# Whole score blocks in the inversion of the recurrent stage, with the level masks in VectorE's operation on each product

### Which function is being tuned?

```python
def wkv_scan(state0, r, w, k, v, kk, a, reverse):
    # S <- S diag(w) - (S kk)(kk*a)^T + v k^T, y = S r;  state0 (B, H, N, N), inputs (B, T, H, N)
    def step(S, inp):
        r_t, w_t, k_t, v_t, kk_t, a_t = inp
        sa = jnp.einsum('bhij,bhj->bhi', S, kk_t)
        S = (S * w_t[:, :, None, :] - sa[..., None] * (kk_t * a_t)[:, :, None, :]
             + v_t[..., None] * k_t[:, :, None, :])
        return S, jnp.einsum('bhij,bhj->bhi', S, r_t)
    s_final, ys = lax.scan(step, state0, xs, reverse=reverse)

def rwkv_mixer(u, uc, ...):
    ...
    for (dec, kd, a), (dec_c, kd_c, a_c), rev in zip(dirs, dirs_c, (False, True)):
        s_ctx, y_c = wkv_scan(s0, rc, dec_c, kd_c, vc, kkc, a_c, rev)
        _, y = wkv_scan(s_ctx, r, dec, kd, v, kk, a, rev)
```

### What was edited?

GpSimd no longer makes the blocks of each level. It adds the identity to the masked scores of a group once (`add_diagonal`), and all products of the inversion take the whole I + L. The constant masks become the identity minus the level's blocks, and VectorE's operation on a product, which was a subtraction from the identity or an addition to it, becomes a multiplication by that mask. The waits of the levels are counted per group. The first steps of two groups of the next round, and VectorE's operations on them, move into the end of the scan; the scores move to earlier steps of it. The values are turned once per head pair, ahead of the first round, and the products with them get their own place beside the last level, where VectorE copies them. One of the three copies `neg_w` goes from ScalarE to VectorE, the placing of the decay on the diagonal (`trans`) from VectorE to GpSimd, and the exponentials and feature products change their order.

```diff
-        step_lo = [at(f"step_lo{i}", [P, UNITS, CH], R_W + k * TOK) for i, k in ((1, 4), (2, 5), (3, 6), (4, 7))]
...
-            BANK_X, BANK_XT = (4, 2, 6), (5, 3, 7)
+            BANK_X, BANK_XT = (2, 6, 4), (3, 7, 5)
...
-            def step_blocks(pool, r, li, g):
-                mask = masks[:, d, 5:6, :] if li == 0 else masks[:, 1 - d, 5 + li:6 + li, :]
+            def add_diagonal(pool, r, g):
+                eye = K_["ident2"][:, 0:CH].rearrange("p (a b) -> p a b", a=1).broadcast_to([P, UG, CH])
                 pool.wait_ge(wkv_masked.sem, wkv_masked.at(r * NTT + 2 * g + 2))
-                pool.tensor_tensor(step_lo[li][:, of_group(g), :], sc[:, of_group(g), 0, :], mask.broadcast_to([P, UG, CH]),
-                                   ALU.mult).then_inc(lo_masked.sem, 1)
+                pool.tensor_tensor(sc[:, of_group(g), 0, :], sc[:, of_group(g), 0, :], eye, ALU.add).then_inc(diag_ready.sem, 1)
...
-                                mm = pe.matmul(in_bank(BANK_X[g])[hr(1 - b), i, :], step_lo[li][hr(b), n, :], x_inv[hr(b), n, :],
+                                mm = pe.matmul(in_bank(BANK_X[g])[hr(1 - b), i, :], sc[hr(b), n, 0, :], x_inv[hr(b), n, :],
                                                start=True, stop=True)
...
+                    def values_product(r, g):
+                        pe.wait_ge(xt_ready[g].sem, xt_ready[g].at((r + 1) * PER_GROUP))
+                        for i, n in enumerate(units(g)):
+                            for b in range(2):
+                                mm = pe.matmul(ps[hr(b), BANK_XT[g], (UG + i) * CH:(UG + i + 1) * CH], sc[hr(b), n, 2, :],
+                                               v_rw[ROUNDS[r][0]][hr(b), n // 2, hr(n % 2)], start=True, stop=True)
+                        mm.then_inc(mv_ready.sem, 1)
...
-                        for g in range(GROUPS):
-                            first_step(r, g)
+                        first_step(r, 2)
+                        block_product(r, 0, 0)
+                        block_product(r, 0, 1)
                         if r >= 1:
                             pe.wait_ge(round_done.sem, round_done.at(r))
...
                             low_rank(r + 1, 0, slots[0])
+                        block_product(r, 0, 2)
...
-                        SCORES_AT = {2: 0, 3: 1, 5: 2, 6: 3, 8: 4, 9: 5}
+                        SCORES_AT = {2: 0, 3: 1, 4: 2, 5: 3, 6: 4, 7: 5}
+                        FIRST_AT = {9: 0, 10: 1}
...
+                            if more and i in FIRST_AT:
+                                first_step(r + 1, FIRST_AT[i])
...
-                        for g in range(GROUPS):
-                            act.wait_ge(w_ready.sem, w_ready.at(GROUPS * r + g + 1))
-                            act.activation(neg_w[:, of_group(g), :], ps[:, 2 + g, :].rearrange("p (a b) -> p a b", b=P),
-                                           ACT.Copy, scale=-1.0).then_inc(w_copied.sem, 1)
+                        w_out(r, 0)
+                        if more:
+                            decay_before(r + 1)
+                        w_out(r, 2)
...
-                        dve.tensor_tensor(lx[:, of_group(g), :], eye, in_bank(BANK_X[g]), ALU.subtract).then_inc(t_ready.sem, 1)
+                        dve.tensor_tensor(lx[:, of_group(g), :], level_mask(r, li + 1), in_bank(BANK_X[g]),
+                                          ALU.mult).then_inc(t_ready[g].sem, 1)
...
-                        for g in range(GROUPS):
-                            for li in range(LEVELS):
-                                step_blocks(pool, r, li, g)
+                        for g in range(GROUPS):
+                            add_diagonal(pool, r, g)
+                        place_decay(pool, r)
...
-        M.append(np.stack([strict, incl, strict, incl, -1.0 * lv[0], -1.0 * lv[0].T] + lv[1:]))
+        M.append(np.stack([strict, incl, strict, incl, np.eye(CH) - lv[0], np.eye(CH) - lv[0].T] + [np.eye(CH) - q for q in lv[1:]]))
```

More of the change, by code:

```diff
@@ L1651, in build_trunk @@
         neg_w = at("neg_w", [P, UNITS, P], R_W + 8 * TOK)
-        step_lo = [at(f"step_lo{i}", [P, UNITS, CH], R_W + k * TOK) for i, k in ((1, 4), (2, 5), (3, 6), (4, 7))]
-        step_lo.insert(0, at("step_lo0", [P, UNITS, CH], R_G + 3 * TOK))
-        v_rw = at("v_rw", [P, NTT, P], R_W + 10 * TOK)
+        v_rw = [at(f"v_rw{i}", [P, NTT, P], R_W + k * TOK) for i, k in enumerate((10, 5))]
         f = [at(f"f{i}", [P, NT], R_N + (KD + k) * TOK) for i, k in enumerate((0, 1, 4, 5, 6, 7))]
         f.append(tmp("f6", [P, NT]))
-        step_lo.append(tmp("step_lo5", [P, UNITS, CH]))
         y_sum = [at(f"y_sum{i}", [P, NT], R_N + (2 + i) * TOK) for i in range(2)]
@@ L1673, in build_trunk @@
         wkv_scores, wkv_masked = sem("wkv_scores"), sem("wkv_masked")
-        lx_ready, t_ready, step_ready = sem("lx_ready"), sem("t_ready"), sem("inv_step")
-        x_ready, xt_ready, lo_masked = sem("x_ready"), sem("xt_ready"), sem("step_blocks_masked")
+        lx_ready, step_ready = sem("lx_ready"), sem("inv_step")
+        x_ready, xt_ready, t_ready = ([sem(f"{n}{g}") for g in range(3)] for n in ("x_ready", "xt_ready", "t_ready"))
+        diag_ready, inverted = sem("scores_with_diagonal"), sem("inverted")
+        decay_placed = sem("decay_placed")
         end_copied = sem("ends_copied")
@@ L1740, in feature_products @@
                 link(eng.tensor_tensor(f[1][:, :], f[1][:, :], u[:, K_OF + hp, :], ALU.mult))
+                eng.wait_ge(exps_out.sem, exps_out.at(5 * r + 1))
+                eng.tensor_tensor(rho, rho, u[:, R_OF + hp, Q], ALU.mult)
+                eng.wait_ge(exps_out.sem, exps_out.at(5 * r + 2))
+                link(eng.tensor_tensor(bk[:, 1, :], bk[:, 0, :], f[1][:, :], ALU.mult))
+                eng.tensor_tensor(bk[:, 0, :], bk[:, 0, :], f[2][:, :], ALU.mult)
+                eng.wait_ge(exps_out.sem, exps_out.at(5 * r + 3))
+                eng.tensor_tensor(ar[:, 0, :], ar[:, 0, :], kk_n[:, hp, :], ALU.mult).then_inc(features.sem, 1)
                 if d == 0:
@@ L1782, in first_features @@
-                dve.tensor_tensor(bk[:, 0, :], bk[:, 0, :], f[2][:, :], ALU.mult).then_inc(features.sem, 1)
+                dve.tensor_tensor(ar[:, 0, :], ar[:, 0, :], kk_n[:, 0, :], ALU.mult).then_inc(features.sem, 1)
                 dve.wait_ge(rsq_ready.sem, rsq_ready.at(2))
                 dve.tensor_tensor(kk_n[:, 1, :], kk_n[:, 1, :], y_sum[1][:, :], ALU.mult).then_inc(kk_raw.sem, 1)
-            def blocks_until(r, li, g):
-                return r * BLOCKS + (li * GROUPS + g if r == 0 else g * LEVELS + li) + 1
@@ new lines, in place_decay @@
+            def place_decay(pool, r):
+                i2 = K_["ident2"][:, 0:CH].rearrange("p (a b) -> p a b", a=1).broadcast_to([P, NCH, CH])
+                cd = chunk_decay[:, r % 2, :].rearrange("p (a b) -> p a b", b=1).broadcast_to([P, NCH, CH])
+                pool.wait_ge(exps_out.sem, exps_out.at(5 * r + 5))
+                if r >= 1:
+                    pool.wait_ge(state_ready.sem, state_ready.at(r * NCH))
+                pool.tensor_tensor(trans[:, :, :], i2, cd, ALU.mult).then_inc(decay_placed.sem, 1)
@@ L1804, in first_ends, with values_done, nat_done @@
                 link(pool.tensor_copy(kd_sum[0][:, :], f[1][:, :]))
-                step_blocks(pool, 0, 0, 0)
+                for g in range(GROUPS):
+                    add_diagonal(pool, 0, g)
                 pool.wait_ge(exps_out.sem, exps_out.at(4))
                 link(pool.tensor_tensor(bk_end[:, 1, :], bk_end[:, 0, :], f[1][:, :], ALU.mult))
-                for g in range(1, GROUPS):
-                    step_blocks(pool, 0, 0, g)
-                for g in range(GROUPS):
-                    step_blocks(pool, 0, 1, g)
                 pool.tensor_tensor(bk_end[:, 0, :], bk_end[:, 0, :], f[2][:, :], ALU.mult).then_inc(features_end.sem, 1)
-                for li in range(2, LEVELS):
-                    for g in range(GROUPS):
-                        step_blocks(pool, 0, li, g)
-            TURNED = [(1, 0, 2, 3) if d == 0 else (1, 2, 3) for _, d in ROUNDS]
-            turns_before = [sum(len(x) for x in TURNED[0:r]) for r in range(len(ROUNDS) + 1)]
-            def turn_done(r, i):
[L1821 to L1826, removed]
+                place_decay(pool, 0)
+            def turn_done(r, i):
+                return nat_turned.sem, nat_turned.at(2 + 3 * r + i)
+            def values_done(hp):
+                return nat_copied.sem, nat_copied.at(hp + 1)
+            def nat_done(r):
+                return nat_copied.sem, nat_copied.at(2 + r + 1)
             def score_bank(tt):
@@ L1883, in spans_of, with decay_through, growth, decay_before @@
                         return (f[4], f[3], f[5]) if ROUNDS[r][1] == 0 else (f[5], f[6], f[4])
-                    def decays_to(r):
-                        before, through, _ = spans_of(r)
+                    def decay_through(r):
+                        act.wait_ge(exps_in.sem, exps_in.at(r + 1))
```

(165 more changed lines are left out.)

67 lines of the change are left out of this document (27 added, 40 removed).

### Where does the old version spend its time?

How to read it: one execution, slowest core, us unless ns; L and a number is a source line. 1 busy time by engine, 2 the same in 40 slices (tenths; PEclk the granted TensorE clock), 3 DMA queues, 4 the chain that set the end, 5 groups by cost and what they waited for, 6 DMA issues and landing times. The chain is left out here.

```text
span 3414.1 us, 67095 instructions
## 1 busy us (share of the span) xinstructions
PE 3246.4 (95%) x28066; PEld 2771.1 (81%) x28066; DVE 1818.7 (53%) x2653; ACT 1166.7 (34%) x1855; POOL 515.7 (15%) x424
## 2 busy tenths in 40 slices
PE   6999999999988899999999999999999978899998
PEld 5888888886657778888888888888895767689897
DVE  4552554665675555543554553554565765555353
ACT  3331222225664333321222331222225653344231
POOL 2000002001607510000002000001102556220000
PEclk9999999999989999999999999999999998999999
DMA  5331221441000012222221232222342000023232
GB/s 203 94 103 60 92 97 63 137 158 65 2 17 4 4 56 80 92 96 76 92 86 56 92 97 82 86 92 74 113 132 78 2 19 3 28 86 95 90 92 92
DMA packets 68289, 263.64 MB, mean 77 GB/s; under 512 B 7552, under 2 KB 8704, under 8 KB 67456
## 3 DMA queue, kind: packets, MB, share of 16 engines
q1 hardware_dynamic: 67664, 256.95, 23.1%
q10 hardware_dynamic: 432, 3.88, 0.3%
HBM read 258.70 MB, written 2.10 MB: 76 GB/s over the span
## 5 line engine op out<-in xcount | busy, mean ns | idle before, releaser
L240 PE MATMUL ps<-hn_hi,w_hi 128*128 128x512 f32 (+1 forms) x3520 | 864.9, 327 | 17.7 <-DVE hn_lo L457 6.1
L240 PE MATMUL ps<-hn_hi,w_lo 128*128 128x512 f32 (+1 forms) x3520 | 865.2, 327 | 0.0
L240 PE MATMUL ps<-hn_lo,w_hi 128*128 128x512 f32 (+1 forms) x3520 | 860.7, 326 | 0.0
L217 ACT ACTIVATE w_hi<-raw 128x1024 fp32r<-128x1024 f32 (+1 forms) x300 | 338.6, 1129 | 1375.5 <-PE ps L240 1221.1
L222 DVE TENSOR_TENSOR w_lo<-raw,w_hi 128x1024 fp32r<-128x1024 f32 (+1 forms) x300 | 396.9, 1323 | 469.0 <-ACT w_hi L217 461.6
L240 PEld LDWEIGHTS ps<-hn_hi,w_hi 128*128 128x128 f32 x3520 | 547.8, 190 | 82.1 <-issue 17.7
L240 PEld LDWEIGHTS ps<-hn_lo,w_hi 128*128 128x128 f32 x3520 | 548.3, 190 | 58.2
L240 PEld LDWEIGHTS ps<-hn_hi,w_lo 128*128 128x128 f32 x3520 | 544.9, 190 | 57.8
L240 PE MATMUL ps<-g_lo,w_hi 128*128 128x512 f32 (+1 forms) x1424 | 404.2, 351 | 0.0
L240 PE MATMUL ps<-g_hi,w_hi 128*128 128x512 f32 (+1 forms) x1424 | 398.4, 347 | 6.1 <-DVE g_lo L894 6.1
L240 PE MATMUL ps<-g_hi,w_lo 128*128 128x512 f32 (+1 forms) x1424 | 398.7, 347 | 0.0
(11 more groups left out here) (273 smaller groups left out, 3904.9 us busy)
## 6 DMA issues: line engine op xcount, KB each, us to landing
raw<-wgu SPq DMA_DIRECT2D x176, 512.0 KB, 3.6
w_mod_one<-wmod SPq DMA_DIRECT2D x100, 512.0 KB, 3.6
raw<-wdn SPq DMA_DIRECT2D x64, 704.0 KB, 4.1
raw<-win SPq DMA_DIRECT2D x44, 512.0 KB, 4.7
w_mod_two<-wmod SPq DMA_DIRECT2D x28, 512.0 KB, 3.8
w_mod_first<-wmod_first SPq DMA_DIRECT2D x4, 2048.0 KB, 23.3
raw<-wout SPq DMA_DIRECT2D x16, 512.0 KB, 3.6
h<-xT ACTq DMA_DIRECT2D x1, 3072.0 KB, 8.4
```

The costliest lines, as they stand in the source:

```text
L217: act.activation(w_hi[s][:, 0:kt, :].rearrange("p k n -> p (k n)"), raw[s][:, 0:kt * P], ACT.Copy).then_inc(hi_ready[s].sem, 1)
L240: mm = pe.matmul(out[:, o:o + b - a], w[:, k, :], m[:, k, a:b], start=(k == 0 and w is w_hi[s] and m is mov_hi), stop=(k == kt - 1 and w i ...
```

### How long did it take before?

| | |
|---|---|
| time, median of 3 runs | 3412.66 us (3402.32 to 3414.62) |
| profiled execution, own time | 3415.89 us |
| its span | 3414.1 us |
| mean granted TensorE clock | 0.983 |
| TensorE products busy | 3246.4 us (95%) |
| VectorE / ScalarE / GpSimd busy | 1818.7 / 1166.7 / 515.7 us (53% / 34% / 15%) |

### Did it help?

New time over old: 0.9941, so faster.

The changed kernel takes 3390.94 us (median of 9 runs, 3388.12 to 3398.03); the kernel before, in 9 runs beside it, 3413.93 us. The ratio is 0.9941, with a 95% interval of 0.9928 to 0.9953: 0.59% faster, about 20 us.

The account below looks back on a forecast made before the run. TensorE was taken to bound the recurrent stage, by work and waits between rounds. Boundaries, first round and 1 us per round made 17 us a layer, 34 in both, taken as 32: 3381 us, between 3360 and 3402.

Parts of the forecast that it names:

- The main cause: Between rounds, TensorE waits for GpSimd's masked blocks; removing 15 of 18 GpSimd operations per round removes the third group's wait.
- the three boundaries of a layer: From a scan's last outputs to the next first step products: 6 us saved at the first, 3 to 4 at each other.
- The clock: After the first boundary's gap, the low-rank product takes 2.92 us against 1.55 later, at a granted clock of 0.70.
- The overlap with the scan: Two of three first steps and their inverses go under the scan; counted within the 6 us at the first boundary.
- the term for the rest of the round: Splitting the scaled copies over two engines and filling waits at the round's end: 1 us more per round.
- 1 us for each first round: The first round of each layer was put at 1 us saved.
- The way to the slower side: Scores in earlier scan steps wait 6 us for late features in six rounds, giving 3420 us; chance of slower 0.06.

### Why was the prediction right in its main point, and short in its sum?

**The main cause was right, and larger than forecast.** The gain comes from TensorE's wait between two rounds for GpSimd, which made the blocks of all six levels of a group of units before the next group's first. With GpSimd's order alone changed to level by level in the kernel before, the kernel is 0.41% faster (a ratio of 0.9959, 0.9944 to 0.9973), of the 0.59% of the whole change (0.9941, 0.9928 to 0.9953). The prediction priced the three boundaries of a layer (from the last outputs of one round's scan to the first step products of the next) at 6 us for the first and 3 to 4 for each of the others, 24 to 28 us in both layers. The six measured boundaries shrank from 50.9 to 20.7 us, by 30.2. The first of the first layer was right (6.3); the others gave 4.5, 2.7, 6.9, 6.8 and 3.0. The second layer gave more because there the second boundary had nearly as long a wait as the first (2.3 and 2.6 us) and the same granted clock in its round (0.90).

**The clock was read rightly, and is the smaller part.** The prediction took the low-rank product's 2.92 us against 1.55 as the price of standing still, and said that the clock would come back. In the profiled execution the granted clock of the rounds after the first, between 0.90 and 1.00 before, is 1.00 throughout. With two useless products put into the same wait of the kernel before, so that TensorE does not stand still in it, the ratio is 0.9983 (0.9973 to 0.9993): about 6 us are the clock. The clock of single executions also falls elsewhere: with GpSimd's order alone changed, a fourth round without that wait was granted 0.91.

**The overlap with the scan was not what paid.** The prediction counted the two first steps (the products that begin the next round's inversion) under the scan into its 6 us at the first boundary. With all first steps behind the scan again, in the changed kernel, the ratio is 0.9947 (0.9929 to 0.9964), which cannot be told from the full change's 0.9941. The overlap is not free: the boundaries are 6.5 us shorter with it (20.7 against 27.2), but the six scans 1.6 us longer (58.2 against 56.6), in single executions.

**The step that failed is the term for the rest of the round.** The prediction added "1 us more per round" for splitting the scaled copies (`neg_w`) over two engines and filling waits at the end of the round, and 1 us for each first round: 10 us in eight rounds. It got nothing. The profiled stage became 27.7 us shorter, less than the boundaries alone gave, and from the first step product to the start of the last outputs the eight rounds took 299.8 us before and 304.3 after, 4.5 longer. The waits for the scaled copies did go (0.7 us in each of eight rounds, 5.6 in all), but two things took as much and more.

First, the idle time in which TensorE waits for its own instructions rose from 24.9 to 37.5 us in the eight rounds: the second round's 2,650 small products and weight loads come in 11 packets, one about every 4 us, and with the waits for GpSimd gone there is less time under which the next packet loads. That this is instruction loading is shown twice: each of the 45 idle times ends 2.1 to 2.9 us after the start of an instruction packet, and with half the instructions in the levels and as many columns (the products being other than the reference's) this idle time fell to 8.1 us and the kernel to 3348.01 us. That lost slack raises it is shown in part, by one profiled execution each: with GpSimd's order alone changed, and TensorE's products in their old order, it was 30.7 us, and with the wait kept and filled with useless products 25.9. The rest of the rise came with the rest of the change, and no run holds its parts apart.

Second, the scans, which took in the first steps and the scores at earlier places, grew from 70.2 to 74.3 us in the eight rounds. With them the first rounds, where 1 us each was forecast, became 0.75 and 0.95 us longer up to their last outputs: their scans took 1.3 and 0.7 us more. With the first steps behind the scan again, the six scans still took 56.6 us against 54.0, so most of their growth has another cause, which stays open. The turning of the values ahead of the first scores did not lengthen them, since it fits into a wait for VectorE's features that was there before.

The forecast of 34 us, taken as 32, thus became about 20 by the ratio and 23 by the medians.

The Trainium skill, in "Runtime: NRT & Kernel Launch", section "Instruction fetch mechanics", says that instructions are refilled in blocks of 16 KiB, which agrees with the 42 packets of 0.69 MB in four rounds, and that the cost of crossing a block is "mostly hidden". In this stage that holds for 37 of 82 packets; behind the other 45 the trace has 37.5 us of idle time, and the measurement decides.

**The way to the slower side was not taken.** The prediction feared that the scores, moved to earlier steps of the scan, would wait for the features. No such wait stands in the trace from the second round on; the features that the second round's scores take were finished at 1056.4 us, and the first score product of the scan began at 1061.04.

What the remaining third of the gain is, beyond GpSimd's order, stays open: the overlap and the copies that moved are each of the size of the intervals.

### What carries over to other kernels?

When one engine prepares operands for several groups, the order in which it makes them can matter more than how much it makes (here GpSimd's work stayed the same): let it finish for all groups what is needed first, and try that reordering by itself before a rewrite, since here it alone gave about two thirds of the gain. Price a wait together with the clock after it, but keep the two apart: filling the wait with idle products shows the clock's part. Where a stretch is made of thousands of small products, look for idle time of "issue" at even distances; taking other waits away then pays less than their sum, and fewer, wider instructions may pay more: here half the instructions in the levels of the inversion took 43 us, in a kernel whose products are no longer the reference's.

### What did the runs show of the hardware that was not expected?

TensorE can be held up by the loading of its own instructions: of 82 packets of 16 KB, some 4 us apart, 45 were followed by 0.2 to 1.8 us of idle time, 37.5 us in the two stages, and 8.1 us were left with half the instructions in the inversion. A wait for another engine can hide this loading, so that taking the wait away brings some of it out: with GpSimd's order alone changed it rose from 24.9 to 30.7 us. Products of 64 x 64 with 128 moving columns, with half the weight loads, did the same number of columns in less time than twice as many with 64: 30.6 us less in six rounds, of which 8.9 us are busy time.
